# Single picks alternating through eight gather slots, with each head pair's selection in 15 steps

## What was changed

All gathers of a layer go one pick at a time through eight slots of the arena, in the order of `PLACE`: the 16 `down` picks of block 0, then one `down` pick of `g` and one `up` pick of `g-1` alternately. No ring buffer is lent. `top_k` is cut into 15 steps, and a step stands after each of three dots out of four, in the two blocks before its picks are needed. ScalarE makes a block's diagonals before it waits for the next block's `gelu`. Ten of the twelve parts of layer 1's modulation are loaded and multiplied during the gathered stage of layer 0 (after the `up` picks of blocks 4 to 13), the last two during that of layer 1. Six of the last block's `up` picks are summed on VectorE (`mix_last`) and not on TensorE.

```diff
+SLOTS = 8
...
+SHADOW = 4
+STEPS = 15
+HIDDEN = [range(10), range(10, 12)]
...
+def gather_order():
+
+    order = [("down", 0, k) for k in range(GSLOTS)]
     for g in range(1, BLOCKS):
...
+        for k in range(GSLOTS):
+            order += [("down", g, k), ("up", g - 1, k)]
+    return order + [("up", BLOCKS - 1, k) for k in range(GSLOTS)]
...
+LAST_MIXED = (8, 10, 11, 13, 14, 15)
...
+        def gslot(kind, g, k):
+
+            return G_arena[:, PLACE[kind, g, k] % SLOTS]
...
             load_weights("wq0", 4)
-            load_weights("mod1", 2)
+            sp.wait_ge(S["pq"], 8)
+            load_mod1_bias(0)
+            load_weights("mod1", 6)
+            sp.wait_ge(S["mod"], mod_part(1, 4, 0))
+            load_mod1_bias(1)
+            for c in range(6, 10):
+                load_weight(mod_load(1, c))
...
+            sp.wait_ge(S["pq"], 16)
+            load_mod1_bias(2)
+            load_weights("mod1_rest", 2)
             load_weights("in2", 2)
...
+                for i, (kind, g, k) in enumerate(ORDER):
                     t, hh = g // 8, g % 8
...
+                    if kind == "down" and k == 0:
                         pool.wait_ge(S["idx_ready"], 8 * l + g // 2 + 1)
...
+                    if i >= SLOTS:
+                        before, of, j = ORDER[i - SLOTS]
+                        if before == "down":
+                            pool.wait_ge(S["down_used"], GSLOTS * (BLOCKS * l + of) + j + 1)
+                        else:
+                            pool.wait_ge(S["up_used"], up_no(l, of, j))
+                    elif l and i == 0:
+                        pool.wait_ge(S["x_peer"], NT * l)
+                    pool.indirect_dma_start(
+                        out=gslot(kind, g, k), out_offset=None, in_=a[kind],
+                        in_offset=bass.IndirectOffsetOnAxis(ap=idx_all[:, t, 16 * hh + k:16 * hh + k + 1], axis=0)).then_inc(
+                        S[f"gathered{i % SLOTS}"], 16)
...
                 for g in range(BLOCKS + 1):
...
                     if g:
                         diagonals(g - 1)
+                    if g < BLOCKS:
+                        gelu(g)
+                    for c in hidden(l, g - 1):
+                        mod_part_out(1, c, 0)
+                    for c in hidden(l, g - 2):
+                        mod_total_out(1, c, 0)
...
                 def down(g):
                     t, hh = g // 8, g % 8
                     for k in range(GSLOTS):
-                        row = gslot(l, k)
-                        v.wait_ge(S[f"gathered{k}"], 16 * (block_no(l, "down", g) + 1))
+                        row = gslot("down", g, k)
+                        wait_gathered(v, l, "down", g, k)
                         v.scalar_tensor_tensor(out=row, in0=row, scalar=1.0, in1=h[:, t], op0=ALU.mult,
                                                op1=ALU.mult, accum_out=act[:, t, 16 * hh + k:16 * hh + k + 1]).then_inc(
                             S["down_used"], 1)
+                        n = GSLOTS * (g % 2) + k
+                        if g < BLOCKS - 2 and n % 4 < 3 and n - n // 4 < STEPS:
+                            top_k(g // 2 + 1, n - n // 4)
...
+                def mix_last():
+                    t, g = NT - 1, BLOCKS - 1
+                    v.wait_ge(S["peer_w"], BLOCKS * (l + 1))
+                    for i, k in enumerate(LAST_MIXED):
+                        w = act[:, t, 16 * (g % 8) + k:16 * (g % 8) + k + 1]
+                        wait_gathered(v, l, "up", g, k)
+                        if i:
+                            link(v.scalar_tensor_tensor(out=mixed_up, in0=gslot("up", g, k), scalar=w, in1=mixed_up,
+                                                        op0=ALU.mult, op1=ALU.add))
+                        else:
+                            link(v.tensor_scalar(mixed_up, gslot("up", g, k), w, None, ALU.mult))
+                    link(v.tensor_tensor(mixed_up, mixed_up, mod[:, 5], ALU.mult))
+                    link(v.tensor_tensor(x[:, t], x[:, t], mixed_up, ALU.add))
...
                     weight(g)
-                    if g % 2 == 0 and g // 2 < 7:
-                        top_k(g // 2 + 1)
...
+                        ins.then_inc(S["up_used"], 1)
+                    if g == SHADOW:
+                        pe.wait_ge(S["cB"], 4 + l)
+                        pe.wait_ge(S["pq_ev"], 8 * (l + 1))
+                        pe.wait_ge(S["ps_ev"], 8 * (l + 1))
+                    for c in hidden(l, g):
+                        mod_parts(1, c, 0)
+                    for c in hidden(l, g - 1):
+                        pe.wait_ge(S["in_modb"], 64 * (2 + c // 4 + l))
+                        mod_total(1, c, 0)
 
             peer(0)
-            pe.wait_ge(S["cB"], 4)
-            pe.wait_ge(S["in_modb"], 128)
-            pe.wait_ge(S["x_peer"], NT)
-            modulation(1, MOD_PARTS[1])
-            pe.wait_ge(S["mod_ev"], mod_part(1, 12, 0))
+            pe.wait_ge(S["mod_ev"], mod_part(1, 10, 0))
```

More of the change, by code:

```diff
@@ L86, with hidden, up_picks, up_no @@
 MOD_PARTS = [[(c, ctx) for c in range(12) for ctx in range(2 if l == 0 and c < 4 else 1)] for l in range(2)]
-def gather_blocks():
-    order = [("down", 0)]
-    for g in range(1, BLOCKS):
[L93 to L102, removed]
+SHADOW = 4
+STEPS = 15
+HIDDEN = [range(10), range(10, 12)]
+def hidden(l, g):
+    c = HIDDEN[l].start + g - SHADOW
+    return [c] if c in HIDDEN[l] else []
+def gather_order():
+    order = [("down", 0, k) for k in range(GSLOTS)]
+    for g in range(1, BLOCKS):
+        for k in range(GSLOTS):
+            order += [("down", g, k), ("up", g - 1, k)]
+    return order + [("up", BLOCKS - 1, k) for k in range(GSLOTS)]
+ORDER = gather_order()
+PLACE = {pick: i for i, pick in enumerate(ORDER)}
+LAST_MIXED = (8, 10, 11, 13, 14, 15)
+LAST_UP = tuple(k for k in range(GSLOTS) if k not in LAST_MIXED)
+UPS = GSLOTS * (BLOCKS - 1) + len(LAST_UP)
+def up_picks(g):
+    return range(GSLOTS) if g < BLOCKS - 1 else LAST_UP
+def up_no(l, g, k):
+    return UPS * l + GSLOTS * g + up_picks(g).index(k) + 1
 def operand(tag, n):
@@ L302, in kn, with enter @@
             return w.rearrange("(k p) n -> p k n", p=P)[:, :, c0:c0 + n]
-        loads, freed, wat = [], [], {}
+        loads, slots, freed, wat = [], [], [], {}
+        turn = list(range(RING))
+        def enter(load, used):
+            turn.append(turn.pop(0))
+            slots.append(turn[-1])
+            loads.append(load)
+            freed.append(used)
         def stream(tag, aps, used):
             wat[tag] = len(loads)
[L309 to L318, removed]
+            for c, ap in enumerate(aps):
+                enter(ap, used(c))
         stream("mod0", [kn(a["mod_w"][0], 512 * c, 512) for c in range(4)], lambda c: ("modp", mod_part(0, c, 1) + 1))
@@ L340, in mod_load, with wait_gathered @@
         def mod_load(l, c):
-            return wat["mod1"] + c if l else wat["mod0"] + c if c < 4 else wat["mod0_rest"] + c - 4
+            first = ("mod0", 0) if c < 4 else ("mod0_rest", 4)
+            if l:
+                first = ("mod1", 0) if c < 10 else ("mod1_rest", 10)
+            return wat[first[0]] + c - first[1]
         def slot(i):
             _, k, n = loads[i].shape
-            return ring[:, i % RING, 0:k * n].rearrange("p (k n) -> p k n", k=k)
+            return ring[:, slots[i], 0:k * n].rearrange("p (k n) -> p k n", k=k)
         w_landed = [S[f"w_landed{i}"] for i in range(RING)]
         def wait_weight(eng, i):
[L352 to L359, removed]
+            eng.wait_ge(w_landed[slots[i]], 16 * sum(loads[j] is not None and slots[j] == slots[i] for j in range(i + 1)))
+        def gslot(kind, g, k):
+            return G_arena[:, PLACE[kind, g, k] % SLOTS]
+        def wait_gathered(eng, l, kind, g, k):
+            i = PLACE[kind, g, k]
+            eng.wait_ge(S[f"gathered{i % SLOTS}"], 16 * ((len(ORDER) * l + i) // SLOTS + 1))
         g_landed = [S[f"g_landed{i}"] for i in range(2)]
@@ L371, in program @@
         moe_landed = w_landed + [S[f"moe_landed{i}"] for i in range(RING, 6)]
-        streamed = [16 * sum(load is not None for load in loads[i::RING]) for i in range(RING)] + [0, 0]
+        streamed = [16 * sum(load is not None and k == i for load, k in zip(loads, slots)) for i in range(RING)] + [0, 0]
         hdn = mo(4, T)
@@ L460, in _, with load_mod_bias, load_mod1_bias @@
         def _(sp):
[L461 removed]
+            def load_mod_bias():
                 for j in range(4):
[L464 removed]
+                    src = a["mod_b"][0:1, :].rearrange("o (g j n) -> o j g n", g=3, j=4)[:, j]
                     sp.dma_start(modb[32 * j:32 * j + 1], src).then_inc(S["in_modb"], 16)
+            def load_mod1_bias(g):
+                for j in range(4):
+                    c = 4 * g + j
+                    sp.dma_start(modb1[32 * j:32 * j + 1], a["mod_b"][1:2, 512 * c:512 * c + 512]).then_inc(S["in_modb"], 16)
             def load_gain(i):
@@ L472, in load_weight @@
```

(108 more changed lines are left out.)

109 lines of the change are left out of this document (35 added, 74 removed).

## The program it belongs to

```python
def peer_ffn(h, w_q, sub_keys, down, up):
    ...
        q = (xb @ w_q).reshape(n, PEER_HEADS, 2, PEER_DHALF)
        s = jnp.einsum('thpk,pnk->thpn', q, sub_keys).astype(jnp.float32)
        s_top, i_top = lax.top_k(s, PEER_TOPK)
        cand_s = s_top[:, :, 0, :, None] + s_top[:, :, 1, None, :]
        cand_i = i_top[:, :, 0, :, None] * PEER_NKEYS + i_top[:, :, 1, None, :]
        best_s, best_pos = lax.top_k(cand_s.reshape(n, PEER_HEADS, -1), PEER_TOPK)
        idx = jnp.take_along_axis(cand_i.reshape(n, PEER_HEADS, -1), best_pos, axis=-1)
        gate = jax.nn.softmax(best_s, axis=-1)
        u = jnp.take(down, idx, axis=0)
        act = jax.nn.gelu(jnp.einsum('thkd,td->thk', u, xb))
        v = jnp.take(up, idx, axis=0)
        return jnp.einsum('thk,thkd->td', (gate * act).astype(v.dtype), v)

def first_block(x, c, ctx, c_ctx, mod_w, mod_b, ...):
    ...
    for l in range(DEPTH):
        m = jax.nn.silu(c) @ mod_w[l] + mod_b[l]
        sh1, sc1, g1, sh2, sc2, g2 = jnp.split(m[:, None, :], N_MOD, axis=-1)
        h = rms_norm(x, norm1_g[l]) * (1.0 + sc1) + sh1
        ...
        x = x + g1 * y
        h2 = rms_norm(x, norm2_g[l]) * (1.0 + sc2) + sh2
        x = x + g2 * peer_ffn(h2, peer_w_q[l], peer_sub_keys[l], peer_down[l], peer_up[l])
```

## Baseline

| | |
|---|---|
| median of three runs | 2850.82 us |
| the profiled execution's own time | 2854.81 us |
| its span | 2852.9 us |
| bytes moved, mean rate over the span | 864.07 MB, 303 GB/s |
| of these by the gathers (software queue) | 536.94 MB |
| TensorE busy, share of the span | 2233.7 us, 78% |
| VectorE busy | 1173.6 us, 41% |
| GpSimd busy | 1025.8 us, 36% |
| granted TensorE clock, mean | 0.861 |

### One profiled run, no edit

The page is one execution under the profiler, slowest core; times in us unless marked ns, Lnnn a source line. Parts: engine busy times, 40 slices in busy tenths (PEclk is TensorE's granted clock), DMA queues, the critical chain, the costliest instruction groups (busy, mean ns, idle before and its releaser), DMA issues.

```text
span 2852.9 us, 21674 instructions
## 1 busy us (share of the span) xinstructions
PE 2233.7 (78%) x7751; PEld 1113.1 (39%) x7751; DVE 1173.6 (41%) x2823; ACT 500.8 (18%) x1080; POOL 1025.8 (36%) x1028
## 2 busy tenths in 40 slices
PE   6998946677668687947668667779886889999997
PEld 2463822233223233923223223334455444344333
DVE  1241566766766402566776765410253330011001
ACT  2131111112112112111112111120133010000011
POOL 0000357777777710457777777700000000000000
PEclk9967978898888898978888889889956889999999
DMA  8424589999999968589999999934410069999996
GB/s 323 156 81 156 194 316 379 408 407 409 404 408 409 409 236 306 202 308 407 409 404 409 408 406 409 409 143 161 157 37 0 0 243 393 395 395 393 393 394 237
DMA packets 292267, 864.07 MB, mean 303 GB/s; under 512 B 19368, under 2 KB 26664, under 8 KB 291904
## 3 DMA queue, kind: packets, MB, share of 16 engines
q0 software_dynamic: 147456, 536.94, 47.8%
q1 hardware_dynamic: 144704, 325.73, 30.7%
HBM read 861.54 MB, written 1.05 MB: 302 GB/s over the span
## 4 chain that ended last, share of the span: by engine, by line
PE 59%; DMA 20%; DVE 8%; POOL 5%; ACT 4%; issue 3%; SPq 2%; DVEq 0%; ACTq 0%
PE bank L1705 29%; PE bank L1505 18%; DMA arena<-in_w_up 11%; DMA ring<-in_down,arena 7%; PE bank L1951 5%; POOL ring L564 4%; DMA ring<-in_mod_w 2%; DVE ring L1075 2%; SPq L537 2%; PE bank L1559 1%; POOL arena L564 1%; PE bank L1544 1%; PE bank L1545 1%; DVE arena L1075 1%; PE bank L1610 1%
## 5 line engine op out<-in xcount | busy, mean ns | idle before, releaser
L1705 PE MATMUL bank<-arena 128*128 128x512 f32 x1024 | 512.7, 665 | 400.0 <-ACT arena L711 400.0
L1705 PEld LDWEIGHTS bank<-arena 128*128 128x128 f32 x1024 | 217.4, 216 | 693.6 <-issue 349.2
L1075 DVE SCALAR_TENSOR_TENSOR arena<-arena,h 128x1024 f32<-128x1024 f32 x256 | 312.6, 1225 | 395.3 <-DMA arena<-in_down,arena 386.6
L564 POOL DMA_INDIRECT arena<-in_down,arena x256 | 260.3, 1017 | 559.0 <-DVE arena L1059 481.5
L1705 PE MATMUL bank<-ring,arena 128*128 128x512 f32 x1024 | 444.7, 592 | 0.0
L1075 DVE SCALAR_TENSOR_TENSOR ring<-ring,h 128x1024 f32<-128x1024 f32 x256 | 312.5, 1224 | 15.7 <-DMA ring<-in_down,arena 5.1
L564 POOL DMA_INDIRECT arena<-in_up,arena x256 | 262.7, 1026 | 118.9 <-issue 76.5
L711 ACT ACTIVATE arena<-const,arena 128x128 f32<-128x128 f32 x512 | 195.3, 398 | 579.7 <-PE bank L1705 579.7
L1705 PEld LDWEIGHTS bank<-ring,arena 128*128 128x128 f32 x1024 | 194.6, 190 | 244.9 <-issue 244.9
L564 POOL DMA_INDIRECT ring<-in_down,arena x256 | 258.5, 1010 | 79.7 <-issue 64.3
L564 POOL DMA_INDIRECT ring<-in_up,arena x256 | 244.1, 953 | 80.2 <-issue 75.7
(11 more groups left out here) (380 smaller groups left out, 1962.5 us busy)
## 6 DMA issues: line engine op xcount, KB each, us to landing
ring<-in_w_gate SPq DMA_DIRECT2D x32, 2048.0 KB, 18.1
ring<-in_mod_w SPq DMA_DIRECT2D x24, 2048.0 KB, 15.9
ring<-in_w_up SPq DMA_DIRECT2D x16, 2048.0 KB, 19.2
arena<-in_w_up SPq DMA_DIRECT2D x16, 2048.0 KB, 20.0
ring<-in_w_down SPq DMA_DIRECT2D x16, 2048.0 KB, 14.2
arena<-in_w_down SPq DMA_DIRECT2D x16, 2048.0 KB, 18.9
ring<-in_w_in SPq DMA_DIRECT2D x9, 2048.0 KB, 7.9
ring<-in_peer_w_q SPq DMA_DIRECT2D x8, 2048.0 KB, 8.3
```

Of the source, the lines that this page charges most:

```text
L564: pool.indirect_dma_start(out=gslot(l, k), out_offset=None, in_=table, in_offset=bass.IndirectOffsetOnAxis(ap=idx_all[:, t, 16 * hh + k:16 ...
L1075: v.scalar_tensor_tensor(out=row, in0=row, scalar=1.0, in1=h[:, t], op0=ALU.mult, op1=ALU.mult, accum_out=act[:, t, 16 * hh + k:16 * hh + ...
L1705: ins = pe.matmul(bank[2 * t + c][:, :], diag[:, k % 4], row[:, 512 * c:512 * c + 512], start=hh == 0 and k == 0, stop=hh == 7 and k == GS ...
```

## A guess before measuring

It took the gathered stages as bound by gathers on full DMA engines. Gains of some 80 us, less about 10 for two late parts and some 35 for slot depth, gave 35 to 40 us faster: 2812 us, within 2765 to 2865.

## Timing with the edit

The kernel now needs 1.8% more time.

The changed kernel is slower: 2901.57 us (median of nine runs, 2891.52 to 2917.63) against 2853.77 us for the kernel before on the same chips, a ratio of 1.0175 with a 95% interval of 1.0152 to 1.0197. The profiled execution has a span of 2890.0 us, 37.1 us over that of before; its mean granted clock is 0.92, up from 0.861.

A forecast was written before the change was run, and what follows sets the result against it.

The forecast's parts named there:

- the 68 us of modulation: Layer 1's modulation, between the gathered stages: its 68 us, bound by its weights, leave the path.
- the tail: End of each layer's gathers: 22 us without transfers shrink to some 8 us, 28 us won in all.
- the price of slot depth: Gathered stages, eight slots: late slots pause gathers, 1 to 2 us per selection (14) and modulation part (12), some 35 us.
- the use of a pick: In the 10.3 us slot cycle: 3.7 us left for wait and use, of which the dot takes 1.2.
- The bytes: Ten 2 MB modulation parts cross full DMA engines: about 51 us come back, less idle DMA time; two late parts about 10.
- The weights of the second block: Second block's weights: they fill four ring buffers earlier, a gain of 5 us.
- The stall at the start: Start of each layer's gathers, where VectorE holds slots through selection and dots: about 15 us won in each layer.
- The strongest way to the other side: Eight slots, slack too small at every pick: pace stretched by 5%, two layers lose 66 us, time about 2865 us.
- A slower kernel: Whole kernel: the outcome that the change makes it slower, chance 0.20.

## Review

### Why the prediction was wrong

The main cause: eight slots are too few for gathers that are to keep the DMA engines full. With sixteen slots and nothing else changed the kernel took 2797.72 us in place of 2857.09, which turns the change from no gain into 2.0% faster than the kernel before. (Both have two weight buffers kept free of loads in each gathered stage, the time from a layer's first gather issue to its last; the sixteen slots use them.) In the first stage a pick landed 6.6 us after its issue with eight slots, an estimated five in flight at 1.29 us a pick, and the DMA engines moved 399 GB/s or less from 600 to 700 us; with sixteen slots it landed 14 us after, an estimated eleven in flight, and they moved 407 GB/s there, through a wait of GpSimd of 5.1 us. The second cause: weight loads put into stages whose DMA engines are full. Keeping those two buffers free took four loads out of the stages again and made the changed kernel 44 us faster (2901.57 to 2857.09 us). About 21 us of it are their bytes, by an estimate at 407 GB/s; the other loads also came one at a time instead of up to four together, and what that is worth by itself is not shown.

- The prediction took the 68 us of modulation off the path and shrank the tail. That was right: the time between the two gathered stages fell by 86 us, 68 of modulation and 18 of tail, and the tail of the second stage shrank by 18 us too.
- The step that failed first was the price of slot depth: "I allow 1 to 2 us for each of 14 selections and 12 modulation parts, some 35 us". With the same loads, eight slots instead of sixteen cost 59 us. The prediction set the use of a pick at 1.2 us, the dot, and left out that TensorE takes 2.0 us for a pick from `up`, and that the diagonals of the next block come only after ScalarE has copied out the modulation's products, so that a hold kept GpSimd waiting for 5.4 us and not 1 to 2.
- It also left out a delay on the issuing engine, at nothing and without a reason. An issue on GpSimd that starts during a dot on VectorE ends 0.81 us after the dot. Whole blocks kept the issue time lost to 64 us in all; the alternating order made it 127 us. With the dots replaced by one-operand work of nearly the same length the changed kernel took 47 us less (2854.31 us); with sixteen slots, and the four loads outside the stages, the same edit was worth 8 us.
- The delays do not add up: where one goes, another takes part of its place. Leaving out the products of the hidden modulation took 34 us with eight slots (to 2867.74 us) and nothing with sixteen (2797.72 us with them, 2800.17 us without). Cutting the long selection steps into shorter ones took 20 us (to 2881.55 us). That the missing depth is what they share is the likely reading and not a shown one, since the kernels with sixteen slots also have the four loads outside the stages.
- The bytes were counted in part: 51 us for ten modulation parts in the first stage and about 10 us for two in the second. The hardware queue moved 25.2 MB more in the first stage and 8.4 MB more in the second, some 83 us at 407 GB/s. The weights of the second block, counted as a gain of 5 us, and those of the next layer's queries were among them, and gave nothing back: the time between the stages is 76 us with two of the query loads moved out and without, and the time behind the second stage 973 and 975 us with two of the second block's moved out and without.
- The stall at the start, counted as 15 us won in each layer, was won in part and paid away again. Before, GpSimd waited for VectorE in one piece of 20.3 us there, in the changed kernel 12.2 us in six pieces. But the first 64 gathers took 111.7 and 112.6 us in the two layers, against 112.7 and 112.1 before, because 8.40 MB of weights came beside them in place of 4.19. With 4.19 MB beside them they took 102.4 and 102.7 us, some 10 us won, and with sixteen slots 93.5 and 93.6 us.
- The strongest way to the other side, eight slots that stretch the pace by 5% and lose 66 us, came close: beyond the bytes the two stages lost 28 and 31 us, 4% of their time before. A slower kernel was given one chance in five. Its time of 2865 us does not come out of the prediction's own terms (66 us in place of the 35 give about 2847 us, both together about 2878), and it missed the additional bytes.

What stays open: the stages of the two traces account for 29 us of the 44 us that the moved loads are worth. The profiled executions themselves lie only 22 us apart (spans of 2890.0 and 2868.0 us), as the one with the loads outside was the slowest of its ten and began its gathers 8 us later. Sixteen slots with all loads left inside the stages was not tried, since the lent buffers are those that the loads need.

### What to carry to other kernels

A queue that keeps the DMA engines full pays for its slots with reach: before cutting them, add up the time from issue to landing, the longest use on either consumer and the longest hold between them, and compare with slots times pace. Here 6.6, 2.0 and 5.4 us make 14.0 us; eight slots at 1.29 us reach 10.3 us, and sixteen 20.6 us. So the worth of a delay found in a trace has to be measured in the kernel in which it will be removed: here three such delays were worth 20 to 47 us each with eight slots, and two of them 0 and 8 us in the kernel with sixteen. Work that is moved under a stage with full DMA engines brings its bytes along, and a load that nobody waits for behind the stage is better left there.

### What the runs showed of the hardware

An indirect DMA issue on GpSimd was held up by a dot on VectorE, an instruction that reads two operands from SBUF: of the 474 issues that began during a dot, 448 ended within 0.03 us of the dot's end + 0.81 us, up to 2.0 us long, and the other 26 took the shortest time. Beside a MAX8 over 888 elements, with one operand, 357 of 360 issues took 0.94 us at most. The Trainium skill, in SBUF — State Buffer, section "Who interferes with whom", says that a VectorE instruction with two SBUF inputs contends with a GpSimd instruction that reads SBUF, and that one with a single input, outside the 2-port modes, does not; this case's traces agree, with 0.94 us beside the MAX8. The same section of the Trainium skill infers that a `tensor_tensor`, which also has two inputs, leaves descriptor generation alone; here, with a two-input instruction of another kind, the issues waited, and the measurement decides.

The granted clock of TensorE was 0.85 of 2.4 GHz on the mean from 700 to 900 us with whole blocks of `up` picks, and 0.94 with picks one by one, at about the same busy time (142 and 149 of 200 us). With whole blocks TensorE had stood idle for 11 to 13 us at a stretch between two blocks, and the granted clock was at its lower level of 1.2 GHz for 10 to 14 us once in each block; with single picks it stood idle for 0.6 us between two picks, and the clock was at that level for 3 to 7 us at a time. The stages became no shorter for it.
